# An fp32 instead of a split bf16 triangular inverse in the RWKV heads, with three seams of the program rearranged

## Chip, cores and metric

One core of a Trainium2 chip runs the whole program in one launch. The metric is the time of the device in microseconds (us) of that core; the median of three runs counts.

## What is computed

Two transformer blocks on 512 tokens of width 1024. The part at stake is the second block's RWKV-7 time mix: 16 heads of 64 channels, a recurrence over 512 tokens, then a norm per head, a bonus term and a gate.

```python
def step(state, inp):
    r_t, w_t, k_t, v_t, a_t, b_t = inp
    sa = jnp.einsum('bhvk,bhk->bhv', state, a_t)
    state = (state * w_t[:, :, None, :] + sa[..., None] * b_t[:, :, None, :]
             + v_t[..., None] * k_t[:, :, None, :])
    return state, jnp.einsum('bhvk,bhk->bhv', state, r_t)
...
mean = jnp.mean(y, axis=-1, keepdims=True)
var = jnp.mean(jnp.square(y - mean), axis=-1, keepdims=True)
y = ((y - mean) * lax.rsqrt(var + GN_EPS)).reshape(B, S, RWKV_DIM)
y = y * ln_w.astype(f32) + ln_b.astype(f32)
...
return (y * g.astype(f32)).astype(z.dtype)
```

The second block also takes `z_gate = h @ w_in[...]` for two branch gates and multiplies the other branch's output (NSA attention) by `w_branch_nsa`. In the first block, `x + mixed @ w_out` is followed by an RMS norm and the product with `peer_wq`.

## The kernel before

**The heads' stage** (`rwkv_heads`) works on pairs of heads, `i` from 0 to 7, in chunks of 128 tokens (four chunks, two heads: eight 128x128 triangular systems a pair). For each pair it inverts the eight unit triangular matrices by doubling: `lt` is the strictly lower gram, `first` the blocks of two, and then six levels `s` of `lx` (off-diagonal gram times inverse so far), `between` (its eviction), `xlx` (inverse times that, added into the PSUM banks of the inverse and of its transpose) and `grown` (the eviction of the changed blocks). All operands of these matmuls are pairs of bf16 numbers, high and low: `W3` the inverses, `LT` and `LTm` the gram and its masked copies, `RQ` the between part, `rhs` the right side in the chain. A product is three bf16 matmuls into one bank (`passes`). Every eviction is a copy of the high half by ScalarE (`*_high`) and, behind it, a subtraction by VectorE for the low half (`*_low`).

Each engine has its own hand-written order. In it the inverse of pair `i` stands beside the preparation of pair `i+1` (`keys`, `decay_in`, `rate`, `norm`, `spread`, `decays`), the grams of pair `i` (`gram`, `turn_*`), the chunk-by-chunk chain of pair `i-1` (`rhs`, `u`, `state`, `y`) and the head norm of pair `i-2` (`centre`, `variance`, `over_deviation`, `affine`, `add_bonus`, `gated`, `low_part`). On TensorE, `dense(3)` stands between the two steps of each level as filler: bf16 passes of 512 columns (L3215) for the branch gates' logits, three products (high and low) each. After pair 7's inverse, its chain of twelve parts runs with `dense(16)` behind each part for the NSA branch, and `finish(7)` does the last norm on all 512 tokens at once. Semaphores are counted per name (`RwkvSteps`, `RW_NAMES`).

**Ahead of the stage** stands `nsa_out_to_parts`, which splits the NSA output into high and low tiles and stores both, 1 MB each, when all eight columns of tiles are done. Then `rwkv_squash` is a block of its own: SP (the DMA queue) loads three low-rank tiles and the tables, ScalarE applies tanh and sigmoid. Blocks end with a barrier of all engines. Only then does `rwkv_heads` load `z_pair`, spill x (2 MB) and load the first gate weights.

**Gate weights' splitting** (`GateParts`) lies in an early stage, the product with `w_out` (chunks 0 and 1) and `peer_wq` (chunks 2 to 5) by `stream_product`. Sixteen pieces of the second block's gate weights are loaded, copied to bf16 by ScalarE (L2030), completed by GpSimd (L2034) and stored by SP (L2039). Three raw buffers and two output buffers are in turn. `beside_chunk(c)` says which pieces ScalarE takes behind the high half (L444) of chunk `c`; that high half also needs the previous chunk but one to be multiplied. After chunk 1 comes an RMS norm between chunks (`NormBetween`), each tile of which TensorE turns (L246).

Of the kernel before, what the change touches and what calls it, by code (L numbers as in the profile page):

```python
# [26 lines left out]
P = 128  # L27
D = 1024
S = 512
# [1970 lines left out]
class GateParts:  # L2000
# [119 lines left out]
def rwkv_squash(k, z, tables):  # L2120

    landed, squashed = k.sem("z_low_rank_landed"), k.sem("z_low_rank_squashed")
    with k.nc.Block() as block:
        @block.sync
        def _(sp):
            for n in range(RZ - 3 * KD):
                rows = min(P, RW_COLS - (3 * KD + n) * P)
                sp.dma_start(z[0:rows, n, :], k.dram["z"][3 * KD + n, 0:rows]).then_inc(landed, 16)
            tables.load(k, sp)

        @block.scalar
        def _(act):
            act.wait_ge(landed, 16 * (RZ - 3 * KD))
            act.activation(z[0:64, 0, :], z[0:64, 0, :], ACT.Tanh)
            act.activation(z[:, 1, :], z[:, 1, :], ACT.Sigmoid)
            act.activation(z[0:32, 2, :], z[0:32, 2, :], ACT.Sigmoid).then_inc(squashed, 1)
            act.wait_ge(squashed, 1)


# [4 lines left out]
def rwkv_names():  # L2144

    chain_tensor, chain_scalar, chain_vector = [], [], []
    for c in CHUNKS:
        more = c + 1 < NT
        chain_tensor += [f"rhs{c}", f"u{c}"] + ([f"state{c + 1}"] if more else []) + [f"y{c}"]
        chain_scalar += [f"rhs_high{c}", f"u{c}"] + ([f"decayed{c + 1}"] if 1 <= c + 1 < NT - 1 else []) + [f"y{c}"]  # L2150
        chain_vector += [f"rhs{c}"] + ([f"state{c + 1}"] if more else [])
# [15 lines left out]
            "scalar": ["lt0", "lt1", "x00", "x01"] + [n for s in LEVELS for n in (f"between{s}", f"grown{s}0", f"grown{s}1")],  # L2167
            "vector": ["lt0", "lt1", "first", "mask1", "x00", "x01"]
                      + [n for s in LEVELS for n in [f"between{s}"] + ([f"mask{s + 1}"] if s < STAGES - 2 else [])
                         + [f"grown{s}0", f"grown{s}1"]],  # L2170
# [7 lines left out]
            "tensor": ["y_turned"],  # L2178
        },
# [69 lines left out]
def rwkv_heads(k, low_z, oh, ol, tables, shared, nsa_out):  # L2249
# [10 lines left out]
    with ExitStack() as stage:  # L2260
# [4 lines left out]
        masks = sb("level_masks_16", [P, STAGES - 2, P], BF16)  # L2265
# [33 lines left out]
        raw = LTm[:].rearrange("p s h l m t -> p (s h l m t)").bitcast(F32).rearrange("p (n d c) -> p n d c", n=2, c=P)  # L2299
# [20 lines left out]
        def changed(h, slot, b, l):  # L2320
# [4 lines left out]
            inner = bass.AP(W3[:].tensor, W3[:].offset + h * 3072 + l * 1536 + slot * 512 + first, [[6144, P]] + dims)  # L2325
# [3 lines left out]
        def last_grown(h, slot, l):  # L2329

            rows = slice(0, HALF)
            inner = W3[rows, h, l, xt_at(slot)].rearrange("p m (two b) -> p m two b", two=2)[:, :, 1, :]
# [3 lines left out]
        def between_parts(s, l):  # L2336
# [3 lines left out]
            out = RQ[rows, s % 2, :, l].rearrange("p h m (n two b) -> p h (m n) two b", two=2, b=b)[:, :, :, 0, :]  # L2340
# [3 lines left out]
        def passes(left, right):  # L2344

            return [(left(0), right(0)), (left(0), right(1)), (left(1), right(0))]

        loaded = tables.loaded
        z_landed = [k.sem(f"rw_z_landed{n}") for n in range(2)]
# [8 lines left out]
        cleared, cleared_late, eyed, masked = [k.sem(f"rw_{n}") for n in ("cleared", "cleared_late", "eye_ready", "masks_ready")]  # L2358
# [3 lines left out]
        with nc.Block() as block:  # L2362
            @block.sync
            def _(sp):
# [63 lines left out]
            def _(pool):  # L2428
# [5 lines left out]
                pool.memset(eye[:, 1], 0.0).then_inc(cleared, 1)  # L2434
                pool.memset(G2[0], 0.0).then_inc(cleared, 1)

                def start_inverse(i):
                    steps.begin("invert", i)
                    if i == 0:
                        pool.wait_ge(eyed, 1)  # L2440
                    steps.wait("chain", "tensor", i - 2, f"u{NCH - 1}")
                    steps.done("invert", pool.tensor_copy(W3[:, :, :, xt_at(i % 2)].rearrange("p h l m t -> p h l (m t)"),
                                                          eye[:].rearrange("p l m t -> p l (m t)").unsqueeze(1).to_broadcast(
                                                              [P, 2, 2, NCH * P])), "eye")
# [53 lines left out]
            def _(dve):  # L2498
# [3 lines left out]
                dve.tensor_copy(masks[:], tables.levels[:]).then_inc(masked, 1)  # L2502
                dve.tensor_copy(eye[:, 0], k.ident[:].unsqueeze(1).to_broadcast([P, NCH, P])).then_inc(eyed, 1)
# [73 lines left out]
                def low_of_gram(i):  # L2577
                    steps.begin("invert", i)
                    for h in range(2):
                        steps.wait("invert", "scalar", i, f"lt{h}")  # L2580
                        invert(dve.tensor_tensor(LT[:, h, 1], by_chunk(ps[:, bank_xt(h, i % 2), :]), LT[:, h, 0], ALU.subtract),
                               f"lt{h}", hold=h == 1)
                    steps.wait("invert", "gpsimd", i, "eye")
                    mark(0)
                    out = W3[:, :, :, xt_at(i % 2)].rearrange("p h l m (e two) -> p (h l) m e two", two=2)[:, :, :, :, 1]
                    src = LT[:].rearrange("p h l m (e two) -> p (h l) m e two", two=2)[:, :, :, :, 1]
                    mask = pair[:].unsqueeze(1).unsqueeze(1).to_broadcast([P, 4, NCH, HALF])
# [3 lines left out]
                def masked_gram(i, s):  # L2591
                    if s == 1 and i == 0:
                        dve.wait_ge(masked, 1)
# [4 lines left out]
                    invert(dve.tensor_tensor(LTm[:, s % 2].rearrange("p h l m t -> p (h l m) t"),  # L2598
                                             LT[:].rearrange("p h l m t -> p (h l m) t"),
                                             masks[:, s - 1, :].unsqueeze(1).to_broadcast([P, 4 * NCH, P]), ALU.mult), f"mask{s}")  # L2600

                def first_low(i):
                    for h in range(2):
                        steps.wait("invert", "scalar", i, f"x0{h}")
                        invert(dve.tensor_tensor(W3[:, h, 1, 1], by_chunk(ps[:, bank_x(h, i % 2), :]), W3[:, h, 0, 1], ALU.subtract),
                               f"x0{h}")
# [83 lines left out]
                for i in range(KD):  # L2690
# [53 lines left out]
                    if more:  # L2744
                        low_of_gram(i + 1)
# [1538 lines left out]
```

## Time and profile before

| | us |
|---|---|
| median of three runs | 3048.85 |
| lowest, highest | 3046.53, 3050.88 |
| the profiled execution | 3045.99 |
| its span in the trace | 3044.2 |
| TensorE, VectorE, ScalarE, GpSimd busy | 2761.3, 2143.8, 1238.6, 936.7 |
| first load of the heads' stage to the next stage's first load | 1991.88 to 2574.42 |

The profiled execution is 2.86 us under the median and 1.8 us longer than its span. PE is TensorE's matmuls, PEld its weight loads, DVE VectorE, ACT ScalarE, POOL GpSimd, SPq the DMA queue's issues. Matmuls are pipelined, so that the length of one is a latency; the distance between starts tells what it costs. PEclk is the granted clock of TensorE, 1.00 for 2.4 GHz and 0.50 for 1.2 GHz.

### The profile page before, as it was taken

The numbers are of one execution on the slowest core, as the hardware profiler recorded it, in microseconds if no ns is written. First come the engines' busy times: TensorE is split into PE (matmuls) and PEld (weight loads), VectorE is DVE, ScalarE is ACT, GpSimd is POOL, SyncE is SP. The second block draws the span as 40 slices with busy tenths as digits, with TensorE's granted clock in tenths as the row PEclk, the third lists the DMA queues.
The fourth block names the chain that finished last, engine by engine and source line by source line (L and its number), as shares of the span: only waits on it lengthen the run. The fifth ranks groups of instructions, "written<-read, shape, count | busy, mean of one in ns | idle before, by whom it ended". The sixth has DMA issues, their size and how long they took to land. (4 is left out here: it accounts for less than half of the span.)

```text
span 3044.2 us, 53724 instructions
## 1 busy us (share of the span) xinstructions
PE 2761.3 (91%) x20933; PEld 1742.6 (57%) x21115; DVE 2143.8 (70%) x3855; ACT 1238.6 (41%) x2050; POOL 936.7 (31%) x563
## 2 busy tenths in 40 slices
PE   8896998978999999999979999958888887889998
PEld 4443455655677777777745566636766664344444
DVE  6793469998788888888866367746667762577743
ACT  4333334478333333333340367634444432343321
POOL 0762344510555555555410222132333321000000
PEclk9657999999999999999989999978999988999999
DMA  4006434567999999999743322031111113623221
GB/s 143 28 1 220 151 118 149 178 243 276 385 374 365 365 359 358 367 364 363 260 152 95 96 74 60 16 137 35 57 34 34 35 55 125 240 83 111 84 104 49
DMA packets 277672, 513.25 MB, mean 169 GB/s; under 512 B 19376, under 2 KB 166448, under 8 KB 275312
## 3 DMA queue, kind: packets, MB, share of 16 engines
q1 hardware_dynamic: 240624, 376.48, 36.4%
q0 software_dynamic: 36864, 134.23, 11.3%
q8 instruction: 125, 2.05, 0.3%
q14 instruction: 59, 0.48, 0.1%
HBM read 445.05 MB, written 65.60 MB: 168 GB/s over the span
## 5 line engine op out<-in xcount | busy, mean ns | idle before, releaser
L1829 PE MATMUL banks<-gated_lo,v_hi 128*128 128x384 bf16 (+2 forms) x1536 | 335.0, 273 | 0.0
L1829 PE MATMUL banks<-gated_hi,v_lo 128*128 128x384 bf16 (+2 forms) x1536 | 335.0, 273 | 0.0
L1829 PE MATMUL banks<-gated_hi,v_hi 128*128 128x384 bf16 (+2 forms) x1536 | 335.0, 273 | 0.0
L1667 POOL DMA_INDIRECT gathered_u<-in_u_rows,first_tile_rows x128 | 212.3, 1659 | 299.2 <-DVE gathered_dots L1775 157.2
L1672 POOL DMA_INDIRECT gathered_v<-in_v,first_tile_rows x128 | 175.3, 1370 | 201.6 <-DVE x_tokens L1767 181.8
L2470 POOL MEMSET between<- 128x2048 bf16 x48 | 86.7, 1805 | 320.5 <-PE banks L3151 320.5
L1829 PEld LDWEIGHTS banks<-gated_hi,v_hi 128*128 128x128 bf16 x1536 | 150.2, 98 | 55.6
L1816 PE MATMUL banks<-act_hi,u_hi 128*128 128x384 bf16 x512 | 168.1, 328 | 12.0 <-DVE u_lo L1753 12.0
L1737 ACT CAST gated_hi<-gated 128x384 bf16<-128x384 f32 x128 | 65.5, 512 | 253.0 <-DVE gated L1789 242.0
L1767 DVE SCALAR_TENSOR_TENSOR x_tokens<-gathered_v,gathered_weights,x_tokens 128x1024 f32<-128x1024 f32 x128 | 164.1, 1282 | 6.1 <-issue 1.8
L1187 PE MATMUL banks<-act_hi,early_u_hi 128*128 128x384 bf16 x512 | 168.3, 329 | 0.0
L1816 PE MATMUL banks<-act_lo,u_hi 128*128 128x384 bf16 x512 | 168.1, 328 | 0.0
L1187 PE MATMUL banks<-act_lo,early_u_hi 128*128 128x384 bf16 x512 | 168.0, 328 | 0.0
L1816 PE MATMUL banks<-act_hi,u_lo 128*128 128x384 bf16 x512 | 167.9, 328 | 0.0
L1187 PE MATMUL banks<-act_hi,early_u_lo 128*128 128x384 bf16 x512 | 167.9, 328 | 0.0
L1829 PEld LDWEIGHTS banks<-gated_hi,v_lo 128*128 128x128 bf16 x1536 | 139.5, 98 | 38.9
L1775 DVE CUSTOM_DVE_ANT_0 gathered_product<-gathered_u,first_tile_normed 128x1024 f32<-128x1024 f32 x128 | 156.0, 1219 | 4.8 <-DMA gathered_u<-in_u_rows,first_tile_rows 4.8
L480 DVE TENSOR_TENSOR late_w_lo<-late_raw,late_w_hi 128x4096 bf16<-128x4096 f32 (+1 forms) x20 | 86.3, 4315 | 101.6 <-ACT late_w_hi L444 101.6
L1171 POOL TENSOR_TENSOR early_u_lo<-shared_room,early_u_hi 128x1024 bf16<-128x1024 f32 x51 | 114.3, 2242 | 124.0 <-ACT early_u_hi L1199 124.0
L1829 PEld LDWEIGHTS banks<-gated_lo,v_hi 128*128 128x128 bf16 x1536 | 139.5, 98 | 22.3
L526 PE MATMUL banks<-act_hi,late_w_hi 128*128 128x512 bf16 x345 | 131.2, 380 | 1.0 <-DVE act_lo L265 0.6
L526 PE MATMUL banks<-act_lo,late_w_hi 128*128 128x512 bf16 x345 | 131.3, 380 | 0.4
(593 smaller groups left out, 7611.2 us busy)
## 6 DMA issues: line engine op xcount, KB each, us to landing
shared_room<-in_u SPq DMA_DIRECT2D x128, 512.0 KB, 3.9
shared_hi<-in_v SPq DMA_DIRECT2D x64, 512.0 KB
shared_lo<-in_v SPq DMA_DIRECT2D x64, 512.0 KB
gate_tables<-gate_piece SPq DMA_DIRECT2D x12, 2048.0 KB, 8.6
gate_group<-gate_tables SPq DMA_DIRECT2D x32, 768.0 KB
late_raw<-in_ffn_up SPq DMA_DIRECT2D x22, 1024.0 KB, 7.2
early_gelu<-early_gelu_columns SPq DMA_DIRECT2D x64, 192.0 KB, 1.9
gelu_early_rows<-early_gelu SPq DMA_DIRECT2D x32, 384.0 KB
```

Source lines behind the costliest of these rows:

```text
L480: dve.tensor_tensor(lo, raw, hi, ALU.subtract).then_inc(lo_done, 1)
L526: m = pe.matmul(bank(c, j), w[:, d, cols], x[:, d0 + d, :], **flags)
L1171: eng.tensor_tensor(self.ul[:, n], self.u_raw[:, i % 4], self.uh[:, n], ALU.subtract).then_inc(self.u_lo, 1)
L1187: ins = pe.matmul(self.k.ps[:, self.bank(i), 0:DT], u[:, i % EARLY_RING, d, :], x[:, d, P:], start=m == 0, stop=m == 3 * KD - 1)
L1667: pool.indirect_dma_start(gu[:, n % GROUP, :], None, u_table, bass.IndirectOffsetOnAxis(ap=rows.index[:, 0, n:n + 1], axis=0)).then_inc(gu ...
L1672: pool.indirect_dma_start(gv[:, n % GROUP, :], None, v_table, bass.IndirectOffsetOnAxis(ap=rows.index[:, 1, n:n + 1], axis=0)).then_inc(gv ...
L1737: act.copy(wh[:, j, :], gh[:, j % 2, :]).then_inc(w_hi, 1)
L1767: dve.scalar_tensor_tensor(k.x[:, 0, :], gv[:, j, :], wts[:, slot, j:j + 1], k.x[:, 0, :], ALU.mult, ALU.add).then_inc(added, 1)
L1775: dve.tensor_tensor_reduce(prod[:], gu[:, j, :], rows.first[:], 1.0, 0.0, ALU.mult, ALU.add, dots[:, slot, j:j + 1]).then_inc(dotted, 1)
L1816: m = pe.matmul(ps[:, SCORE_BANK + j, 0:DT], u[:, j, d, :], x[:, d, P:], start=(d == 0 and n == 0), stop=(d == KD - 1 and n == 2))
L1829: m = pe.matmul(ps[:, bank, to:to + width], v[:, j, cols], w[:, j, tok:tok + width], start=start and n == 0 and to == 0, stop=stop and n = ...
L2470: steps.done("invert", pool.memset(RQ[:, s % 2], 0.0), f"zero{s}")
```

## The change

1. The inverse is in fp32: `W3`, `LT`, `LTm`, `RQ` and `rhs` hold fp32 numbers, every triple of bf16 matmuls becomes one fp32 matmul, and each eviction is one copy. ScalarE evicts head 0 of the gram, of the first inverse and of `grown`, all of `between`, and `rhs`; VectorE evicts head 1. The bf16 copies of identity and masks are gone; a bf16 tile of zeros clears the bank.
2. `beside_chunk` gives two pieces each to chunks 1 and 2, three each to 3 and 4, six to 5.
3. `rwkv_squash` is gone. Its loads stand at the head of the heads' stage, the tables' loads behind pair 0's; ScalarE squashes there first.
4. The last pair's norm and output run chunk by chunk: `normed_chunk`, `out_chunk`, `squares_and_root`, `high_chunk`, `turn_chunk`.
5. The NSA output is stored in eight pieces of two tile columns.

```diff
-        return {1: range(0, 6), 3: range(6, 8), 4: range(8, 12), 5: range(12, self.count)}.get(c, ())
+        return {1: range(0, 2), 2: range(2, 4), 3: range(4, 7), 4: range(7, 10), 5: range(10, self.count)}.get(c, ())
...
-        W3 = sb("inverses", [P, 2, 2, 3, NCH, P], BF16)
-        LT = sb("low_t", [P, 2, 2, NCH, P], BF16)
-        LTm = sb("low_t_masked", [P, 2, 2, 2, NCH, P], BF16)
-        RQ = sb("between", [P, 2, 2, 2, NCH, P], BF16)
-        eye = sb("inv_start", [P, 2, NCH, P], BF16)
-        rhs = sb("rhs", [P, 2, P], BF16)
+        W3 = sb("inverses", [P, 2, 3, NCH, P])
+        LT = sb("low_t", [P, 2, NCH, P])
+        LTm = sb("low_t_masked", [P, 2, 2, NCH, P])
+        RQ = sb("between", [P, 2, 2, NCH, P])
+        zeros = sb("bank_zeros", [P, S], BF16)
+        rhs = sb("rhs", [P, P])
...
+                for n in range(RZ - 3 * KD):
+                    rows = min(P, RW_COLS - (3 * KD + n) * P)
+                    sp.dma_start(low_z[0:rows, n, :], k.dram["z"][3 * KD + n, 0:rows]).then_inc(low_landed, 16)
                 load_pair(0)
+                tables.load(k, sp)
...
-                def between_low(i, s):
-                    steps.wait("invert", "scalar", i, f"between{s}")
-                    out, bank = between_parts(s, 1)
-                    high, _ = between_parts(s, 0)
-                    invert(dve.tensor_tensor(out, bank, high, ALU.subtract), f"between{s}")
...
+                def grown(i, s):
+                    steps.wait("invert", "tensor", i, f"xlx{s}1")
+                    out, bank = grown_parts(1, i, s)
+                    invert(dve.tensor_copy(out, bank), f"grown{s}1")
...
-                            for n, (one, other) in enumerate(passes(lambda l: left[:, h, l, m, :],
-                                                                    lambda l: blocks(W3[:, h, l, 1], b, 0)[:, m])):
-                                ins = pe.matmul(out, one, other, start=n == 0, stop=n == 2)
+                            ins = pe.matmul(out, left[rows, h, m, :], blocks(W3[rows, h, 1], b, 0)[:, m], start=True, stop=True)
...
-                                for one, other in passes(lambda l: W3[:, h, l, xt, m, :],
-                                                         lambda l: blocks(RQ[:, s % 2, h, l], b, 0)[:, m]):
-                                    pe.matmul(bank, one, other, start=False, stop=True, skip_group_check=True)
+                                pe.matmul(bank, W3[:, h, xt, m, :], blocks(RQ[:, s % 2, h], b, 0)[:, m],
+                                          start=False, stop=True, skip_group_check=True)
...
+                for c in CHUNKS:
+                    for part in range(max(1, 3 * c), 3 * c + 3):
+                        chain(KD - 1, part)
+                    normed_chunk(c)
+                    out_chunk(c)
...
+                    if part >= 3 and part % 3 == 0:
+                        turn_chunk(part // 3 - 1)
+                turn_chunk(NCH - 1)
...
-            for n, part in enumerate((hi, lo)):
-                sp.wait_ge((high, low)[n], KD)
-                sp.dma_start(k.dram["nsa_parts"][:, n], part[:]).then_inc(stored, 16)
-            sp.wait_ge(stored, 32)
+            for d in range(0, KD, 2):
+                for n, part in enumerate((hi, lo)):
+                    sp.wait_ge((high, low)[n], d + 2)
+                    sp.dma_start(k.dram["nsa_parts"][:, n, d:d + 2], part[:, d:d + 2, :]).then_inc(stored, 16)
+            sp.wait_ge(stored, 16 * KD)
```

TensorE, pair 0, level 1, before: `lx` (L3133), `decay_in` and `rate_in` of the next pair, dense passes (L3215), then the start of `xlx` (L3147, L3151).

```order
L3133 MATMUL banks<-inverses,low_t_masked 128x64 x24
L3007 MATMUL banks<-z_low_rank,low_rank_w 128x512
L3215 MATMUL banks<-act_hi,gates_w 128x512
L3215 MATMUL banks<-act_lo,gates_w 128x512
L3215 MATMUL banks<-act_hi,gates_w 128x512
L3011 MATMUL banks<-z_low_rank,low_rank_w 128x512
L3147 MATMUL banks<-between,inverses 128x32x2 x3
L3151 MATMUL banks<-inverses,between 128x32x2 x3
```

The same place in the changed kernel; the lines are 20 to 24 further down.

```order
L3155 MATMUL banks<-inverses,low_t_masked 128x64 x8
L3028 MATMUL banks<-z_low_rank,low_rank_w 128x512
L3235 MATMUL banks<-act_hi,gates_w 128x512
L3235 MATMUL banks<-act_lo,gates_w 128x512
L3235 MATMUL banks<-act_hi,gates_w 128x512
L3032 MATMUL banks<-z_low_rank,low_rank_w 128x512
L3167 MATMUL banks<-between,inverses 128x32x2
L3170 MATMUL banks<-inverses,between 128x32x2
```

The place in the row is the same; 24 bf16 matmuls become 8 fp32 ones, and three become one.

ScalarE in the w_out product, from the high half of chunk 1's weights to the first norm tile, before:

```order
L444 CAST w_out_w_hi<-w_out_raw 128x4096
L2030 CAST gate_parts<-gate_parts_raw 128x1024 x6
L444 CAST shared_hi<-shared_room 128x4096
L216 ACT_TABLE_LOAD
L216 ACTIVATE norm_stats<-one_a_row 128x1
L219 ACTIVATE peer_queries,norm_stats<-x_tokens 128x1024
```

and now:

```order
L444 CAST w_out_w_hi<-w_out_raw 128x4096
L2030 CAST gate_parts<-gate_parts_raw 128x1024 x2
L444 CAST shared_hi<-shared_room 128x4096
L2030 CAST gate_parts<-gate_parts_raw 128x1024 x2
L216 ACT_TABLE_LOAD
L216 ACTIVATE norm_stats<-one_a_row 128x1
L219 ACTIVATE peer_queries,norm_stats<-x_tokens 128x1024
```

Four of the six pieces left the place ahead of chunk 2's high half (`shared_hi`); two of them now stand behind it, ahead of the norm.

SP at the start of the heads' stage, before (L2123, L2124 and L2363 are the blocks' branches):

```order
L2124 UNCONDITIONAL_BRANCH
L2128 DMA z_low_rank<-z_columns 128x512 x2
L2128 DMA z_low_rank<-z_columns 32x512
L2246 DMA head_ones<-in_head_ones 128x128
L2246 DMA tri_masks<-in_tri_masks 128x256
L2246 DMA pair_mask<-in_pair_mask 128x64
L2246 DMA level_masks<-in_level_masks 128x640
L2123 UNCONDITIONAL_BRANCH
L2363 UNCONDITIONAL_BRANCH
L2372 DMA z_pair<-z_columns 128x512 x3
```

and now:

```order
L2381 DMA z_low_rank<-z_columns 128x512 x2
L2381 DMA z_low_rank<-z_columns 32x512
L2356 DMA z_pair<-z_columns 128x512 x3
L2361 DMA low_rank_w<-in_rwkv_w_2 64x128
L2361 DMA low_rank_w<-in_rwkv_a_2 64x128
L2361 DMA low_rank_w<-in_rwkv_g_2 128x128
L2361 DMA low_rank_w<-in_rwkv_g_2 32x128
L2230 DMA head_ones<-in_head_ones 128x128
L2230 DMA tri_masks<-in_tri_masks 128x256
L2230 DMA pair_mask<-in_pair_mask 128x64
L2230 DMA level_masks<-in_level_masks 128x640
L2384 DMA kept_x<-x_tokens 128x4x1024
```

One block's end and start are gone, and the tables moved behind pair 0's loads.

## Rows read from the trace of the kernel before

**Rows 1.** Windows: stretch, its length, busy PE, PEld, DVE, ACT, POOL, PEclk, DMA

```profile
2086.47:2448.11 361.64, 314.50 (x3971) 243.44 (x4017) 248.76 (x451) 171.93 (x350) 117.27 (x73) 0.94 0.12 37
2269.71:2331.61 61.90, 53.96 (x665) 42.17 (x671) 42.06 (x77) 28.48 (x58) 19.42 (x13) 0.92 0.12 38
2390.37:2448.11 57.74, 49.53 (x665) 37.91 (x671) 42.64 (x77) 28.86 (x59) 19.44 (x13) 1.00 0.06 20
```

**Rows 2.** TensorE's waits, 2036 to 2500 us: us in total, times, longest

```profile
PE banks L3015 <- DVE shared_room L2537: 11.0, 7, 2.0
...
PE banks L3011 <- ACT shared_room L2784: 6.6, 7, 1.1
...
PE banks L3215 <- DVE inverses L2621: 0.2, 1, 0.2
```

**Rows 3.** TensorE's timeline, end of a chain's y: start, us, line, form, count

```profile
2259.79 0.39 PE L3188 MATMUL banks<-state,r_dec 128*128 128x128 f32 x2
2260.01 0.33 PE L3191 MATMUL banks<-u_tokens,grams_t 128*128 128x64 f32 x2
2260.18 0.39 PE L3192 MATMUL banks<-bkv_tokens,grams_t 128*128 128x64 f32 x2
2260.41 0.39 PE L3191 MATMUL banks<-u_tokens,grams_t 128*128 128x64 f32 x2
2260.63 0.39 PE L3192 MATMUL banks<-bkv_tokens,grams_t 128*128 128x64 f32 x2
2260.85 0.25 PE L3147 MATMUL banks<-between,inverses 128*128 128x64 bf16 x3
...
2261.11 0.25 PE L3151 MATMUL banks<-inverses,between 128*128 128x64 bf16 x3
```

**Rows 4.** TensorE's timeline at a pair's start

```profile
2269.71 1.12 PE L2995 MATMUL banks<-z_low_rank,low_rank_w 128*128 128x512 f32 x2
2270.77 1.12 PE L2996 MATMUL banks<-z_low_rank,low_rank_w 32*128 32x512 f32 x2
...
2273.80 0.61 PE L3114 MATMUL banks<-inv_start,inverses 128*128 128x128 bf16 x8
...
2274.68 0.38 PE L3111 MATMUL banks<-inv_start 128*128 128x512 bf16 x1
```

**Rows 5.** Timeline in the w_out product; in brackets the idle time before

```profile
281.67 1.04 ACT L2030 CAST gate_parts<-gate_parts_raw 128x1024 bf16<-128x1024 f32 x1 [1.80 <-DMA gate_weight_parts<-gate_parts]
...
289.32 3.60 ACT L444 CAST shared_hi<-shared_room 128x4096 bf16<-128x4096 f32 x1
292.94 1.28 ACT L216 ACT_TABLE_LOAD   x1
...
298.01 1.06 ACT L219 ACTIVATE peer_queries<-x_tokens 128x1024 f32<-128x1024 f32 x1 [3.58 <-DVE x_tokens L2075]
...
300.70 1.97 PE L246 MATMUL banks<-ident,first_tile_normed 128*128 128x128 f32 x8 [16.41 <-DVE first_tile_normed L238]
```

**Rows 6.** Timeline at the heads' stage's start

```profile
1984.60 0.32 SPq L3939 DMA_DIRECT2D nsa_out_parts<-nsa_q_lo  x1
1991.88 1.27 SPq L2128 DMA_DIRECT2D z_low_rank<-z_columns  x3
...
1998.80 1.27 SPq L2372 DMA_DIRECT2D z_pair<-z_columns  x3
...
2011.47 0.10 PEld L3215 LDWEIGHTS banks<-act_hi,gates_w 128*128 128x128 bf16 x1 [1.53 <-DMA gates_w<-gate_weight_parts]
```

**Rows 7.** Timeline at the heads' stage's end

```profile
2565.97 0.63 ACT L2874 ACTIVATE y_squares<-x_tokens 128x512 f32<-128x512 f32 x1
...
2572.55 0.69 DVE L2679 TENSOR_TENSOR shared_lo<-heads_out,shared_hi 128x512 bf16<-128x512 f32 x1 [0.68 <-ACT shared_hi L2882]
```

**Rows 8.** TensorE's timeline, at half clock

```profile
2251.01 0.95 PE L3172 MATMUL banks<-bkv_tokens,grams_t 128*128 128x64 f32 x4
2251.76 0.37 PE L3147 MATMUL banks<-between,inverses 128*128 128x64 bf16 x3
```

More of the change, by code:

```diff
@@ L2117 @@
 STAGES = 7
[L2120 to L2137, printed above, removed]
 LEVELS = range(1, STAGES)
@@ L2178, in rwkv_names @@
             "tensor": ["y_turned"],
+        },
+        "last": {
+            "scalar": [f"{n}{c}" for c in CHUNKS for n in ("squares", "gn_root", "out_hi")],
+            "vector": [n for c in CHUNKS for n in ("-", "-", f"centred{c}", "-", f"variance{c}", "-", f"normed{c}", "-", "-", f"out{c}", f"out_lo{c}")],
+            "tensor": [f"y_turned{c}" for c in CHUNKS],
         },
@@ L2626, in chain @@
                         steps.begin("chain", j)
-                    if what == 0:
-                        steps.wait("chain", "scalar", j, f"rhs_high{c}")
-                        steps.done("chain", dve.tensor_tensor(rhs[:, 1, :], ps[:, CHAIN, 0:P], rhs[:, 0, :], ALU.subtract), f"rhs{c}")
                     if what == 2 and c + 1 < NCH:
@@ L2855, in chain @@
                         steps.wait("chain", "tensor", j, f"rhs{c}")
-                        steps.done("chain", act.copy(rhs[:, 0, :], ps[:, CHAIN, 0:P]), f"rhs_high{c}")
+                        steps.done("chain", act.copy(rhs[:], ps[:, CHAIN, 0:P]), f"rhs{c}")
                     if what == 1:
@@ L2912, in _ @@
                     gate(i)
-                    first_high(i)
+                    first_inverse(i)
                     if more:
@@ L2917, in _ @@
                     for s in LEVELS:
[L2918 removed]
+                        between(i, s)
                         if s == 1:
@@ L2966, in outs, with squares_and_root, high_chunk @@
                             branch_high(p + 2 - 2 * KD)
+                def squares_and_root(c):
+                    if c == 0:
+                        steps.begin("last", 0)
+                    two = slice(2 * c, 2 * c + 2)
+                    steps.wait("last", "vector", 0, f"centred{c}")
+                    steps.done("last", act.activation(ysq[:, c, :], yc[:, c, :], ACT.Square), f"squares{c}")
+                    steps.wait("last", "vector", 0, f"variance{c}")
+                    steps.done("last", act.activation(gn[:, 4, two], gn[:, 3, two], ACT.Sqrt), f"gn_root{c}")
+                def high_chunk(c):
+                    cols = slice(c * P, (c + 1) * P)
+                    steps.wait("last", "vector", 0, f"out{c}")
+                    steps.done("last", act.copy(oh[:, KD - 1, cols], o[:, cols]), f"out_hi{c}")
                 for part in range(3 * NCH):
@@ L2971, in _ @@
                     outs(part)
-                finish(KD - 1)
+                    c, what = divmod(part, 3)
+                    if what == 2:
+                        squares_and_root(c)
+                    if what == 1 and c >= 1:
+                        high_chunk(c - 1)
+                high_chunk(NCH - 1)
             @block.tensor
@@ L3097, in low_gram @@
                     steps.wait("first", "vector", i, "at")
+                    steps.wait("invert", "scalar", i - 1, f"grown{STAGES - 1}0")
                     steps.wait("invert", "vector", i - 1, f"grown{STAGES - 1}1")
@@ L3138, in xlx @@
                     xt = xt_at(slot)
-                    steps.wait("invert", "vector", i, f"between{s}")
+                    steps.wait("invert", "scalar", i, f"between{s}")
                     for h in range(2):
@@ L3161, in chain @@
                         steps.begin("chain", j)
+                        steps.wait("invert", "scalar", j, f"grown{STAGES - 1}0")
                         steps.wait("invert", "vector", j, f"grown{STAGES - 1}1")
@@ L3175, in chain @@
                     if what == 1:
-                        steps.wait("chain", "vector", j, f"rhs{c}")
+                        steps.wait("chain", "scalar", j, f"rhs{c}")
                         for h, rows in heads:
-                            for n, (one, other) in enumerate(passes(lambda l: W3[:, h, l, xt, c, :], lambda l: rhs[:, l, rows])):
-                                ins = pe.matmul(ps[:, CHAIN, P + h * HD:P + (h + 1) * HD], one, other, start=n == 0, stop=n == 2)
+                            ins = pe.matmul(ps[:, CHAIN, P + h * HD:P + (h + 1) * HD], W3[:, h, xt, c, :], rhs[:, rows], start=True, stop=True)
                         steps.done("chain", ins, f"u{c}")
@@ L3273, in _, with turn_chunk @@
                         low_gram(i + 1)
+                def turn_chunk(c):
+                    if c == 0:
+                        steps.begin("last", 0)
+                        steps.wait("finish", "vector", KD - 2, "out")
+                    else:
+                        steps.wait("last", "vector", 0, f"out{c - 1}")
+                    steps.wait("last", "vector", 0, f"normed{c}")
+                    steps.done("last", pe.transpose(ps[:, SMALL, c * P:(c + 1) * P], yc[:, c, :], k.ident[:]), f"y_turned{c}")
                 for part in range(3 * NCH):
```

201 lines of the change are left out of this document (105 added, 96 removed).

## The prediction

> **What bounds the kernel now.** I read the windows cut at the pair boundaries first, then TensorE's list of waits, then its timeline, and last the three seams outside the pairs.
>
> The heads' stage handles eight pairs of heads. A pair begins with the gate's matmul (L2995), and six whole pairs lie between its starts at 2086.47 and 2448.11: 361.64 us, 60.3 a pair, with TensorE busy for 314.50 (87%), VectorE for 69% and ScalarE for 48% [rows 1]. So TensorE is near its bound and the others are not. The pair that ran wholly at granted clock 1.00 took 57.74 us, the one at 0.92 took 61.90 [rows 1]: a shift of TensorE's clock shows in the pair's length, which is the mark of an engine that sets the pace. TensorE's idle time is 47 us over six pairs, 7.9 a pair. The list of waits (2036 to 2500 us, 7.75 pairs) says whom it waits for: mostly VectorE, from 11.0 us (the turn of k_dec) down to 0.2 in twelve rows, 38.9 us together, 5.0 a pair; ScalarE 13.9 us in three rows, of which the largest is 6.6 [rows 2]. VectorE is late because the low half of each fp32 number is subtracted there behind ScalarE's copy of the high half.
>
> **The inverse's matmuls: the term that decides.** Three bf16 matmuls (high by high, high by low, low by high) become one fp32 matmul. The program counts per pair 48 such triples in `lx`, 88 in `xlx` (sixteen on each of five levels, eight on the last) and 8 in the chain's `u`: 144. What a triple costs is seen at clock 1.00 from start to start: three triples go from 2260.85 to 2261.11, 0.087 us each [rows 3]. What an fp32 matmul with 64 columns costs is in the same rows, since the chain's y sums are exactly that form: L3191 at 2260.41, L3192 at 2260.63, the next at 2260.85, so 0.22 us each; one that follows a wider matmul took 0.17 (2260.01 to 2260.18) [rows 3]. The durations in those rows (0.39, 0.25) are latencies and overlap; only starts give throughput. I take 0.22, since a run of equal matmuls is what `lx` and `xlx` are, and keep 0.17 as the low bound. The price is 144 x (0.22 - 0.087) = 19.2 us a pair.
>
> The trace shows two weight loads and two matmuls for each fp32 matmul, and 64 columns cost as much as 128 (L3188, 2259.79 to 2260.01, also 0.22): loading the weights sets the time. The Trainium skill, "TensorE: Matmul & The Clock Gate", section "Weight-path perf modes", speaks against this change: its fast weight load works on 128 weights only if they are not FP32. By that page's load time, columns over 1.2 GHz, two loads would be about 213 ns; the trace agrees, with 220.
>
> `first_inverse`: per head now one bf16 clearing matmul, eight 128-column and two 512-column bf16 matmuls, 2273.80 to 2274.68 for the last ten, 0.88 us [rows 4]. After: four fp32 of 128 columns, 4 x 0.22, and one of 512 columns at 1.06 (L2995 to L2996) [rows 4]. That is 0.88 + 1.06 - 0.88 = +1.06 a head, **2.1 a pair**. Sum: 21.3 us of TensorE work a pair, in front of which only 7.9 us of idle time stand. It can't hide.
>
> **What is given back.** VectorE loses per pair all six low parts of `between`, half of its twelve `grown` operations, half of the first inverse and of the grams, and four subtractions in the chain; ScalarE loses half of its `grown` copies. So the waits for VectorE shrink, though not to nothing: after `spread` VectorE must still do one product of 512 columns before k_dec is turned, under three dense passes of filler. I take 4.0 of the 5.0 us. ScalarE's waits (1.8 a pair) stand on its table loads and stay. Fewer gaps also mean fewer falls of the clock: the mean pair is 60.3 - 57.7 = 2.5 us above the one at 1.00, and I take half of that back, 1.3. The masks, now 1024 fp32 instead of 2048 bf16 numbers, lie on VectorE a whole `xlx` ahead of the `lx` that reads them; if that cover went, `lx` would wait, and that is part of rival C. Net: 21.3 - 4.0 - 1.3 = 16.0 a pair, **+128 us** for eight (the last `u` lies in the tail). Ends: at 0.17 a matmul (12.0 + 2.1), all 5.0 and 2.5 given back, 6.6 x 8 = +53; at 0.22, nothing given back and the added work at clock 0.92, 22.8 x 8 = +182.
>
> **Gate weights' splitting.** In chunk 1 of the w_out product ScalarE copies six gate parts ahead of the high half of chunk 2's weights; from the third on each part waits for a store; the fourth is copied at 281.67, and after two more the weights' copy (L444) starts at 289.32. After it come VectorE's low half, the x_tokens sum, ScalarE's squares at 298.01 and the turned tile at 300.70, in front of which TensorE sat idle 16.41 us [rows 5]. With two parts ahead, L444 can start when chunk 0's last bank is done, about 274 (300.70 less the gap of 16.41 and less chunk 1's first 48 passes, 0.21 each for 512 columns at 2.4 GHz); parts 2 and 3 then follow and still wait for their stores. The fourth part, at 281.67 here, ends near 282.7; the table load and its first use (1.28 and 0.20 us) follow, so squares start near 284.2 and the turn 2.69 us later: **-13.8 us**. Chunk 5 gets six parts, five store round trips of some 3.3 us (289.32 less 281.67, less one copy of 1.04, is two), while TensorE still has nearly eight banks of 24 passes ahead of it; if that cover were gone it would wait at the block's end. Bounds: 0, and -16.4.
>
> **Start of the stage.** The low-rank tiles had a block of their own: SP loads them at 1991.88, the next block's first load is issued at 1998.80 [rows 6]. Now z_pair follows at once and the tables behind it. ScalarE's squashing keeps its place, and pair 0's first matmul comes up to 6.9 us earlier, but the dense passes wait for their weights (L3215 at 2011.47 <- DMA [rows 6]), which queue behind 2 MB of spilled x. Of the 6.9 us between the two first loads, SP's issues of the tiles (1.27 us for three) and of four tables (at that rate 1.7) stay ahead of them. I take **-4** (0 to -7). The store of the split NSA output starts earlier, in pieces of two; it was issued at 1984.60 and the next block began at 1991.88 [rows 6]. I take **-3** (0 to -5).
>
> **Tail.** After the last y, ScalarE's squares stand behind its last gates_out and start at 2565.97; out_lo starts at 2572.55; each step covers 512 columns [rows 7]. By chunks only the last quarter of each step stays: the squares-to-out_lo stretch is 6.6 us here [rows 7], and with a quarter of the columns, but whole semaphore steps and short operations as before, I put it at half: **-3.5** (0 to -4.5). The added waits of TensorE for a normed chunk stand behind 16 dense passes.
>
> Sum: +128 - 13.8 - 4 - 3 - 3.5 = +103.7 on the profiled execution's 3045.99. The median is 3048.85, so 3152.6.
>
> **The rivals.**
> *A. fp32 matmuls are paid by columns, not by weight loads* (the other side). For it: L2995's 512 columns took 1.06 us, 0.13 for 64. Then a pair adds 144 x 0.044 + 2.1 - 4.0 - 1.3 = +3.1, in all +25 against -24.3: 3050. It turns faster below 0.13 a matmul. Against it: rows 3, same form, 0.22. By the Trainium skill, the same page's "Back-to-back issue gap" and the four passes that "FP8 and Floating Point Precision", "TensorE Precision Notes", gives for true FP32, four times 64 columns would take about 117 ns, and the estimate would be 3035. 6%: half of it same, half faster.
> *B. The long fp32 stretches pull the clock down.* At half clock two fp32 matmuls took 0.75 us (2251.01 to 2251.76 [rows 8]). If all ran so: 144 x 0.288 + 2.1 - 4.0 = 39.6 a pair, +317: 3341. Against it: the fp32 runs of rows 3 and 4 kept the full clock, 1.06 us of them back to back in one matmul and 0.84 us in four. 4%.
> *C. The waits stay*, only on another row (ScalarE alone behind a longer matmul run, `between` now under no cover): +5.3 x 8 = 42: 3195. 15%.
> *D. The gate split moves the stall instead of ending it*, because chunk 2's weights or the stores land late: 3166. 10%.
> *Forecast*: 65%.
>
> Range: from 3095, about half way to the low bound of the pairs' term (+53), to 3205, which takes in C and the forecast's unknown clock; A, B and the far ends are left out. A difference of 0.2% is about what a measurement of this kernel can tell from none. Slower by more: 94%; within: 3%; faster: 3%.
>
> **What would show it.** A pair of 76 us, TensorE busy over 93% in it; fp32 `xlx` starts 0.22 us apart; the wait for k_dec's turn under 0.5 us each; the turned tile near 287 us with a gap under 4 us; out_lo some 3.5 us nearer to the last dense pass. The prediction is wrong if `xlx` starts are 0.13 apart, if the clock's tenths fall within the pairs, or if the pair stays below 68 us.

## The result and the profile after

The changed kernel takes 3176.98 us (median of four runs, 3163.55 to 3187.64); the kernel before took 3049.86 in its four runs of the same comparison. The ratio is 1.0409, with a 95% interval of 1.0362 to 1.0455. The profiled execution took 3178.0 us against 3045.99, 132.0 us more; 103.7 was predicted.

The rows below answer to those of before. First the pairs, cut at the starts of the gate's matmul (L3016 now), as in [rows 1]: two single pairs and the six whole ones.

```profile
2156.19:2232.34 76.15, 73.77 (x528) 61.53 (x526) 33.81 (x59) 25.15 (x51) 12.68 (x13) 0.96 0.11 34
2310.12:2399.57 89.45, 88.10 (x529) 74.40 (x527) 33.87 (x59) 24.80 (x50) 12.70 (x13) 0.79 0.08 26
2080.88:2566.79 485.91, 473.92 (x3155) 397.74 (x3153) 197.59 (x343) 150.15 (x302) 76.99 (x74) 0.89 0.09 27
```

The columns are those of [rows 1]: stretch, its length, busy TensorE, its weight loads, VectorE, ScalarE, GpSimd, then the granted clock. Six pairs take 485.91 us, 81.0 a pair instead of 60.3. TensorE is busy for 97.5% of it, VectorE for 41% (69% before). But two pairs with the same work (528 and 529 matmuls in the records) differ by 13.3 us, and with them the clock: 0.96 and 0.79.

TensorE's waits from 2010 to 2640 us (us in total, times, longest), which answer to [rows 2]:

```profile
PE banks L3032 <- ACT shared_room L2790: 6.6, 7, 1.0
PE banks L3061 <- ACT kk_norms L2804: 3.9, 5, 0.8
...
PE banks L3036 <- DVE shared_room L2520: 0.9, 4, 0.2
```

The wait for k_dec's turn fell from 11.0 us to 0.9, and all of VectorE's waits together from 38.9 to 2.1. ScalarE's remain, above all the one ahead of `rate_in` (L3032), once in each of seven pairs.

That wait, and what stands behind it, in TensorE's timeline of the pair that took 89.45 us (start, us, line, operands, count, and in brackets the idle time ahead):

```profile
2320.41 1.12 PE L3028 MATMUL banks<-z_low_rank,low_rank_w 64*128 64x512 f32 x2
2321.46 0.39 PE L3235 MATMUL banks<-act_hi,gates_w 128*128 128x512 bf16 x1
2321.69 0.38 PE L3235 MATMUL banks<-act_lo,gates_w 128*128 128x512 bf16 x1
2321.91 0.38 PE L3235 MATMUL banks<-act_hi,gates_w 128*128 128x512 bf16 x1
2323.23 1.12 PE L3032 MATMUL banks<-z_low_rank,low_rank_w 64*128 64x512 f32 x2 [0.95 <-ACT shared_room L2790]
2324.28 0.66 PE L3193 MATMUL banks<-bkv_tokens,x_tokens 128*128 128x64 f32 x4
2324.78 0.39 PE L3167 MATMUL banks<-between,inverses 128*128 128x64 f32 x2
2325.01 0.39 PE L3170 MATMUL banks<-inverses,between 128*128 128x64 f32 x2
2325.23 0.38 PE L3167 MATMUL banks<-between,inverses 128*128 128x64 f32 x2
2325.45 0.56 PE L3170 MATMUL banks<-inverses,between 128*128 128x64 f32 x2
2325.81 0.63 PE L3167 MATMUL banks<-between,inverses 128*128 128x64 f32 x2
2326.24 0.63 PE L3170 MATMUL banks<-inverses,between 128*128 128x64 f32 x2
```

`xlx` starts stand 0.22 us apart (2324.78, 2325.01, 2325.23, 2325.45), and from 2325.8 on 0.43 apart. The same stretch by windows of half a microsecond, TensorE alone (stretch, length, busy time, granted clock; the last two columns are DMA), and the end of it 38 us later:

```profile
2322.50:2323.00 0.50, 0.00 (x0) 1.00 0.00 0
...
2325.00:2325.50 0.50, 0.50 (x7) 1.00 0.00 0
2325.50:2326.00 0.50, 0.50 (x5) 0.51 0.00 0
...
2363.00:2363.50 0.50, 0.50 (x6) 0.94 0.00 0
2363.50:2364.00 0.50, 0.50 (x7) 1.00 0.00 0
```

The clock goes to 0.50 (1.2 GHz) some 2.3 us after the idle 0.95 us, and comes back at 2363, with TensorE busy all the while. Such a stretch at 0.50 is called a fall here; I summed them over the stage. Each of the six whole pairs has one fall, each 1 to 3 us behind this gap, and they last 6.8, 6.8, 10.2, 37.5, 10.2 and 37.5 us, together 109.2 us. Before, the six pairs of [rows 1] had seven falls, the longest 6.8 us, together 41.0. If half of that time is lost to a busy TensorE, it is 54.6 against 20.5 us: 9.1 a pair against 3.4. That is an estimate; the lengths of the pairs give 8.1 and 2.5 ("Why the prediction was right" below).

The seams outside the pairs. ScalarE, VectorE and TensorE in the w_out product, for [rows 5]:

```profile
275.16 3.61 ACT L444 CAST shared_hi<-shared_room 128x4096 bf16<-128x4096 f32 x1 [8.92 <-PE banks L528]
...
281.87 1.05 ACT L2030 CAST gate_parts<-gate_parts_raw 128x1024 bf16<-128x1024 f32 x1 [1.74 <-DMA gate_weight_parts<-gate_parts]
282.93 1.28 ACT L216 ACT_TABLE_LOAD   x1
...
287.89 1.97 PE L246 MATMUL banks<-ident,first_tile_normed 128*128 128x128 f32 x8 [2.47 <-DVE first_tile_normed L238]
```

The gap ahead of the turned tile is 2.47 us instead of 16.41. The queue at the start of the heads' stage, for [rows 6]:

```profile
1969.91 0.32 SPq L3970 DMA_DIRECT2D nsa_out_parts<-nsa_q_lo  x1
1973.91 1.27 SPq L2381 DMA_DIRECT2D z_low_rank<-z_columns  x3
1975.23 1.37 SPq L2356 DMA_DIRECT2D z_pair<-z_columns  x3
```

And the end of the stage, for [rows 7], with one of TensorE's three waits for a normed chunk ahead of it:

```profile
2691.58 0.30 PE L3301 MATMUL banks<-ident,x_tokens 128*128 128x128 f32 x1 [0.63 <-DVE x_tokens L2742]
...
2696.62 3.62 PE L3235 MATMUL banks<-shared_room,gates_w 128*128 128x512 bf16 x16
...
2704.26 0.29 DVE L2757 TENSOR_TENSOR shared_lo<-heads_out,shared_hi 128x128 bf16<-128x128 f32 x1 [0.36 <-ACT shared_hi L2982]
2705.74 0.39 SPq L176 DMA_DIRECT2D late_raw<-in_w_branch_rwkv  x1
```

Between the marks common to both traces the 132.0 us divide like this:

| stretch | before | after | change | predicted |
|---|---|---|---|---|
| up to the first product behind the norm (VectorE's copy L2102 at 330.19, 316.33) | | | -13.9 | -13.8 |
| from there to the stage's first load (1991.88, 1973.91) | | | -4.1 | -3 |
| first load to the first gate matmul | 39.1 | 36.2 | -2.9 | -4 |
| first gate matmul to the first pass for the NSA branch (8 inverses, 7 chains) | 478.7 | 630.1 | +151.4 | +128 for these two |
| last chain beside the NSA passes | 52.2 | 56.5 | +4.3 | |
| last dense passes to the next stage's first load | 12.6 | 9.1 | -3.5 | -3.5 |
| the rest | 469.8 | 470.5 | +0.7 | 0 |

The four stretches outside the pairs and the last chain came to -24.4, against -24.3 predicted. One part of the change costs time where the table doesn't show it: 1.9 us of the last chain's +4.3 are TensorE's three new waits for a normed chunk, so that the tail gave back 1.6 rather than 3.5. The miss is the pairs.

### The profile page after: what moved, and what is told of

It is laid out like the page before. It is cut to its first block and busy times, and to the rows that moved or that the text cites. A ratio compares the mean times of both kernels' runs of the same rounds, so it can differ in the third digit from the quotient of the medians.

```text
span 3176.2 us, 51424 instructions
## 1 busy us (share of the span) xinstructions
PE 2965.5 (93%) x19963; PEld 1932.6 (61%) x19963; DVE 2086.2 (66%) x3742; ACT 1208.4 (38%) x1995; POOL 884.4 (28%) x563
## 5 line engine op out<-in xcount | busy, mean ns | idle before, releaser
L2455 POOL MEMSET between<- 128x1024 f32 x48 | 45.7, 952 | 516.1 <-PE banks L3170 516.1
L2589 DVE COPY inverses<-banks 128x512 f32<-128x512 f32 (+1 forms) x48 | 31.0, 647 | 228.5 <-PE banks L3170 228.5
L3170 PE MATMUL banks<-inverses,between 128*128 128x64 f32 x768 | 155.4, 300 | 0.0
## 6 DMA issues: line engine op xcount, KB each, us to landing
shared_hi<-in_v SPq DMA_DIRECT2D x64, 512.0 KB, 13.1
```

What stands on the lines that cost most here:

```text
L3170: ins = pe.matmul(bank, RQ[:, s % 2, h, m, :], blocks(W3[:, h, xt], b, 1)[:, m], start=False, stop=True, skip_group_check=True)
```

## Experiments

The kernel before ran beside the experiments on their own chips, with medians of 3054 to 3056 us, some 5 us above the 3049.86 of the comparison above; ratios are to those runs. The changed kernel did not run there, so a difference to it in us has some 5 us of doubt. Falls are those of one execution, the profiled one.

**The fp32 inverse alone.** Part 1 of the change on the kernel before; `beside_chunk`, `rwkv_squash`, the last `finish` and the NSA store as before.

> The kernel before with the fp32 inverse alone; gate parts, low-rank tiles' block, last norm and NSA store as before. Theory 1 (the record's price of a matmul holds, the clock was mis-sized): the pairs from the first gate matmul to the first NSA pass took 151 us more in the changed kernel than before (630.05 against 478.69), 66 us of stretches at half clock grew to some 128. So +151 on 3049.9: 3201. Rival (the seams and the inverse disturb each other, the excess over the recorded +128 comes from the seams): 3178. Half-clock stretches of 6.8 to 38 us once in each pair should be in this trace too by theory 1.

3193.8 us (3184.38 to 3197.56), ratio 1.0454 (1.0422 to 1.0485): +139 us. That lies half way between theory 1 (+151) and the rival (+128), and the interval, +129 to +148, holds neither, so the time doesn't decide. The profiled execution shows the mechanism without the seams: one fall in each of the six pairs from 2093 to 2573, of 23.9, 6.8, 10.2, 6.8, 10.2 and 37.5 us.

**The seams alone**, with the old inverse. Parts 2 to 5 of the change; in the last chain VectorE's low half of `rhs` is put ahead of the chunk's output, and the identity's bf16 copy ahead of the tables.

```diff
...
                     normed_chunk(c)
+                    if c + 1 < NCH:
+                        chain(KD - 1, 3 * c + 3)
                     out_chunk(c)
...
```

> The kernel before with the four seams (gate parts spread, low-rank tiles squashed in the heads' stage, last norm by chunks, NSA store in eight pieces) and the old bf16 inverse. Theory 1: the offsets read in the changed kernel's trace carry over: -13.9 gate parts, -4.1 store, -2.9 start of the stage, -3.5 end of the tail, +2.3 for TensorE's waits for a normed chunk and its turns: -22, 3028. The record's sum was -24.3: 3026. Rival (the heads' stage was ahead of nothing and gives the gain back, because the gate weights land later or the clock falls more often): 3040 or more.

3034.73 us (3026.81 to 3040.53), ratio 0.9936 (0.9909 to 0.9962): -20 us. The seams keep their gain by themselves. Its profiled execution isn't free of what the rival named: six whole pairs have fourteen falls, together 78.5 us, against seven and 41.0 in the kernel before.

**The gate parts alone.** One line of the change, part 2.

> The kernel before with the gate parts' splitting spread over the chunks, alone. By the record -13.8; by the rows of the changed kernel (high half of chunk 2's weights at 275.16, turned tile 13.9 us earlier) -13.9: ratio 0.9955 of the kernel before on the same chip. Rival D (the stall only moves): ratio 0.999 to 1.001.

3031.63 us (3024.95 to 3040.48), ratio 0.9927 (0.9908 to 0.9946), -22 us with an interval from -28 to -16. Rival D falls. The stage's first load is issued at 1975.33 in this trace, 16.6 us ahead of [rows 6], and the whole profiled execution is 13.1 us shorter than that of before. The interval leaves out 13.9, and no run shows where the excess comes from. This one line brings as much as all the seams together did (-20), within the intervals; the others are seen only in the stretches of the table.

**One idle stretch filled.** In level 1, where 0.95 us was idle ahead of `rate_in`, there are now six dense passes and the chain's first part.

```diff
-DENSE_AT = [6] + [3] * 12
+DENSE_AT = [6, 6, 0] + [3] * 10
...
-                        dense(3)
+                        dense(DENSE_AT[2 * s - 1])
+                        if s == 1 and chained:
+                            chain(i - 1, 0)
                         if s == 1 and more:
                             rate_in(i + 1)
...
-                        if chained:
+                        if chained and s > 1:
                             chain(i - 1, 2 * s - 2)
...
-                        dense(3)
+                        dense(DENSE_AT[2 * s])
```

> The changed kernel, with the one long idle stretch of TensorE in each pair filled: in level 1 six dense passes and the chain's first part stand between decay_in and rate_in instead of three passes, and none behind xlx. Theory G (the idle time of 0.95 us in front of rate_in, 2 us ahead of each fall of the clock, is its cause): the six whole pairs lose 54.6 us to half clock (109.2 us of it), the first some 8; these falls go, and the gaps with them (6.6), less up to 3 for a wait that may come ahead of the second lx: 3177 - 54.6 - 8 - 6.6 + 3 = 3111, and the pairs' granted clock 1.00. Rival W (the long stretches of fp32 matmuls with 64 columns pull the clock down by themselves): the falls stay, only the gap's 6.6 can go, 3170 to 3177.

3116.29 us, 61 under the changed kernel where theory G expected 66. Four of the five runs lie between 3115.35 and 3120.24; the profiled one took 3132.28. Its windows, for three of its pairs:

```profile
2151.26:2233.90 82.64, 81.43 (x528) 68.87 (x526) 33.87 (x59) 25.25 (x51) 13.09 (x13) 0.86 0.10 31
2233.90:2305.70 71.80, 70.37 (x528) 58.70 (x526) 33.70 (x59) 25.25 (x51) 13.09 (x13) 1.00 0.10 27
2305.70:2377.51 71.81, 70.37 (x528) 58.70 (x526) 33.73 (x59) 24.67 (x50) 13.10 (x13) 1.00 0.10 34
```

Five of six pairs run at clock 1.00; rival W falls. In the first row a fall of 23.9 us is left. It begins at 2174.0, at the end of the other idle stretch of a pair, ahead of the first gram in level 2:

```profile
2174.16 2.04 PE L3061 MATMUL banks<-r_dec,b_dec 64*128 64x128 f32 x8 [0.80 <-ACT kk_norms L2804]
```

**Both idle stretches filled**: `DENSE_AT = [6, 6, 0, 6, 0] + [3] * 8`, three more passes ahead of that gram, none behind the second `xlx`.

> The changed kernel with two idle stretches of each pair filled: the one ahead of rate_in as before, and the one of 0.80 us ahead of the first gram in level 2 (kk_norms of ScalarE), by three more dense passes there and none behind the second xlx. Theory G: with the single gap filled one fall of 23.9 us was left in the profiled execution, right behind that second gap; it goes too, every run lies at 3112 or below (3116.3 less 0.65 x 7), and the pairs take 71.2 us each. Rival: the left fall had another cause, and runs of some 3127 still occur; or TensorE waits for grown ahead of the third lx and the time stays at 3116.

3108.77 us, all four runs from 3107.46 to 3109.09. No pair has a fall:

```profile
2071.02:2497.66 426.64, 418.37 (x3112) 351.91 (x3153) 197.15 (x343) 149.22 (x302) 79.09 (x74) 1.00 0.10 31
```

426.64 us for six pairs, 71.1 each. The runs of the changed kernel lay 24 us apart, these 1.6: the spread was the falls, and the longest of the changed kernel's runs (3187.64) has the lowest mean clock (0.928), the shortest (3163.55) the highest (0.936). Clock and gaps together cost the changed kernel 68 us.

**Part of the fp32 matmuls left out.** L3167 is issued on level 1 only, so the inverse is incomplete and the result with it.

```diff
-                            if s < STAGES - 1:
+                            if s == 1:
                                 bank = ps[:, bank_x(h, slot), cols]...
...
```

> The changed kernel without the xlx matmuls into the banks of the inverse itself on levels 2 to 5 (L3167; the ones into the transposed bank stay): 32 fp32 matmuls of 64 columns fewer in a pair, 256 in all, so that part of the inverse isn't computed. Priced by weight loads (0.22 each from start to start at full clock): -56 at constant clock, 3121, and more if half-clock stretches shorten (0.43 each there). Rival A, priced by columns (0.13): -33, 3144.

3123.55 us (3092.45 to 3127.09), -53. The falls were even longer in its profiled execution (27.3, 34.1, 34.1 and 37.5 us), but two pairs had none:

```profile
2224.25:2289.97 65.72, 63.35 (x464) 51.49 (x462) 33.81 (x59) 25.09 (x51) 13.11 (x13) 1.00 0.11 30
2452.94:2518.67 65.73, 63.35 (x465) 51.49 (x463) 33.78 (x59) 24.99 (x51) 13.10 (x13) 1.00 0.05 17
```

Against a pair of the complete inverse at clock 1.00 with the same gap (72.93 us, in "Filler in one piece" below) that is 7.2 us for 32 matmuls, 0.225 each. The price by columns, rival A's 0.13, falls. That the weight loads set it rests on the rows where 128 columns cost the same 0.22 as 64 (L3204 to L3208 in the last chain, 2667.95, 2668.17, 2668.39).

**Filler inside the long fp32 run.** The three passes behind `xlx` are put into it, one ahead of the third matrix of head 0 and one ahead of the first and the third of head 1; the gap stays.

> The changed kernel with its gap ahead of rate_in left, and the three dense passes that stood behind each xlx put inside it, one after each four matmuls or so. Theory L (a fall is set off by the gap, but lasts long because what follows is a long run of fp32 matmuls with 64 columns): the falls stay, but none of 20 to 38 us; the two of 37.6 shorten to some 7 to 10, which gives back 14 us each: 3150, less or more by what the lost cover ahead of the next lx costs (up to 0.6 a level, 5 levels, 8 pairs: 24). Rival N (what stands on TensorE doesn't matter for the length): falls of over 20 us still stand in two or three pairs, 3177 to 3200.

3197.46 us (3172.88 to 3207.32). The falls didn't get shorter: 20.5, 37.5, 17.1, 20.5, 20.5, 20.5, 37.5 and 3.4 us in the six pairs. Theory L falls as it was put. The edit moved more than it meant to: the gap ahead of `rate_in` grew from 0.95 to 1.16 us in five of the six pairs, and the four falls of 20.5 begin behind the other gap. The falls of 17.1 and 3.4 us begin behind neither; ahead of the first, 30 us ran at clock 1.00 with no idle stretch over 0.22 us:

```profile
2205.50:2235.50 30.00, 29.39 (x241) 1.00 0.17 51
2236.00:2253.00 17.00, 16.65 (x59) 0.50 0.01 3
```

**Filler in one piece.** `DENSE_AT = [6, 3, 6] + [3] * 9 + [0]`: six passes behind the first `xlx`, none behind the last; the gap stays.

> The changed kernel with its gap ahead of rate_in left, and six dense passes in a row instead of three behind the first xlx, taken from behind the last one. In the changed kernel two falls ended right behind the turn and the three dense passes after the first xlx, at 22 to 25 us of the pair, and the two that did not ended only at 53; with the passes spread through xlx they lasted 17 to 38 us. Theory R (a fall, once there, ends when TensorE gets a stretch of wide matmuls back to back): with six in a row none lasts beyond some 12 us, the two of 37.6 lose 14 us less each: 3150, and the runs lie closer together. Rival N (the length doesn't hang on that): falls over 17 us in two or more pairs, median 3170 to 3185. Up to 0.65 a pair can be lost at the end of the pair, where the cover is gone.

3174.46 us (3166.58 to 3193.96), the time of the changed kernel. The six pairs show falls of 10.2, 44.4, 6.8 and 20.5 (both in one pair), and 10.2 us, so theory R falls too. The other two pairs have none (72.93 us, and 74.40 with one more wait of 1.31 us), though the gap is there:

```profile
2427.76 1.12 PE L3032 MATMUL banks<-z_low_rank,low_rank_w 64*128 64x512 f32 x2 [0.95 <-ACT shared_room L2790]
```

```profile
2157.99:2251.25 93.26, 91.13 (x528) 75.77 (x526) 33.93 (x59) 25.52 (x51) 12.69 (x13) 0.76 0.09 28
2414.65:2487.58 72.93, 70.55 (x528) 58.59 (x527) 33.82 (x59) 25.31 (x51) 13.14 (x13) 1.00 0.12 36
```

The same work and the same gap give 93.26 or 72.93 us. So a gap doesn't always make a fall, and two falls of "Filler inside the long fp32 run" show that one can come without it.

Laid side by side, the traces of the six fp32 kernels with a gap left say more than each alone. Of their falls within six whole pairs, all but those two begin at one of the two gaps, and the place goes with the length:

| begins | falls | last, us | end, us from the pair's start |
|---|---|---|---|
| 1.5 to 2.9 us behind the gap ahead of `rate_in` | 11 | 6.8 or 10.2 | 22 to 26 |
| 0.2 to 2.4 us behind the same gap | 9 | 34.1 to 44.4 | 49 to 58 |
| at the gap ahead of the first gram, or up to 1.4 us behind it | 8 | 20.5 to 27.3 | 45 to 52 |

No fall ends between 26 and 44 us of a pair. What holds the clock down until then, and what ends a fall early in eleven cases, no run shows. (The expectation above counts two early ends in the changed kernel; there are four.)

**The best of it.** The seams with the old inverse, the first idle stretch filled, and the last norm's turns one part of the chain later (`part % 3 == 1`).

> The four seams with the old bf16 inverse, and two more edits: the idle stretch ahead of rate_in filled as in the run with the gap filled (six dense passes and the chain's first part ahead of it, no passes behind the first xlx), and the last norm's turns one part of the chain later. Theory G carried over to bf16: the gap (4.6 us over six pairs) goes, but the other gaps of the bf16 kernel (10 to 12 us of waits for VectorE ahead of k_dec's turn, 17 for the grams) stay and the clock still falls behind them; the wait ahead of the second lx grows by up to 0.65 a pair: -2 to 0 for the pairs, -1.9 for the turns: 3031 against 3034.7 of the seams alone. Rival: the gap ahead of rate_in is behind most falls here too: then 30 us of the half-clock loss go, 3005 to 3015.

3028.05 us (3023.4 to 3031.72), ratio 0.9917 (0.9897 to 0.9938). It is faster than both kernels; over the seams alone it gains 7 us by the medians, which the intervals don't separate. The rival falls: ten falls of 3.4 to 10.2 us stay in the six pairs from 2060 to 2431, six of them behind waits for VectorE and four behind the second of ScalarE's gaps (0.77 us here). In bf16 TensorE idles in more places than the one that was filled; a bf16 kernel with both of ScalarE's gaps filled was not run.

## Why the prediction was right, and where its size was off

- **The sign and the range** held: 3177 lies in 3095 to 3205. The sign was earned by the matmul's price. That the range held owes something to luck: it was drawn so high to take in rival C (waits that stay), and what filled that room was the clock.
- **The price of an fp32 matmul** held: 0.22 us read from [rows 3], 0.22 in the trace after, 0.225 by leaving 32 out. So did the triple's 0.087. `first_inverse` was put 0.3 us too high: both heads took 3.93 us (2314.00 to 2317.93) after, 2.18 before (2394.25 to 2396.43), +1.75 a pair instead of 2.1. The term that was off is the fp32 matmul of 512 columns, put at 1.06: from its start to the next it took 0.86 here (2315.11 to 2315.97), though the one in L3016 still takes 1.06.
- **What VectorE's waits give back** was put too low, 4.0 of 5.0. At clock 1.00 a pair grew from 57.74 to 72.93 us, +15.2 (the second is the pair of "Filler in one piece", since the changed kernel's trace has no pair at 1.00; it carries a gap of each kind and the same fp32 work). TensorE's busy time in it grew by 21.0 (49.53 to 70.55), and its idle time fell from 8.2 to 2.4, so some 5.8 came back.
- **The clock is the step that failed.** "Fewer gaps also mean fewer falls of the clock ... I take half of that back, 1.3." The gaps did become fewer, but the two that stand on ScalarE stayed, as the prediction itself said, and the falls behind them lasted longer (18.2 us a pair in place of 6.8). The mean pair lies 81.0 - 72.9 = 8.1 us above one at clock 1.00, against 2.5 before: +5.6 instead of -1.3. Together 15.2 + 5.6 = 20.8 a pair, measured 20.7. Two misses partly cancelled in the 16.0 forecast: the work net of waits came 2.1 lower than its 17.3, the clock 6.9 higher than its -1.3. The six whole pairs grew by 124.3 us instead of 96; the first and the last together by 27.1 instead of 32 (the last has no next pair, so no `rate_in`, no gap ahead of it and no fall until TensorE waits 6.43 us for the NSA weights behind it), and the last chain by 4.3: that is the miss of 28. With both gaps filled the kernel takes 3109 us, on the other side of the forecast.
- **Rival B** had the place but not the cause. It let the fp32 stretches pull the clock down by themselves at a price of 317 us (380 by the same sum with the 0.43 measured at half clock); the run with both gaps filled keeps all those stretches of the six whole pairs at clock 1.00. What is true of it: in the six fp32 kernels with a gap left, falls within the whole pairs last up to 44.4 us, in the four bf16 kernels never over 10.2. Whether the fp32 matmuls keep the clock down once it is down is suggested by that and shown by no run; the two attempts to shorten the falls failed.
- **Its own marks**: pairs of 76 us were read in two of six; the mark "clock's tenths fall within the pairs" came true and pointed at the failed step.
- **Rival C** (waits stay) is out: 14.3 us of waits are left in the stage. **Rival D** is out by the gate parts alone.
- **The tail** came to -3.5, but "The added waits of TensorE for a normed chunk stand behind 16 dense passes" was wrong: three of 0.63 us are in the trace, since ScalarE's squares stand behind its copies of the gates and of the NSA weights.

By the Trainium skill, "TensorE: Matmul & The Clock Gate", section "A second HAM failure mode: psum-queue depth-cycling", short and frequent idles between groups of matmuls can make the clock swing between its two levels. The traces agree in kind, with fewer idles than the page's "frequently" suggests: 0.95 and 0.80 us, once each in a pair of 81 us, stand ahead of all but two of the falls in the whole fp32 pairs, and filling them ended the swings.

## What to carry to other kernels

When an engine that sets the pace gets more work, don't book fewer clock falls for fewer gaps: look which gaps remain, since here a pair lost 8 us to the half clock that followed its gaps, against 1.5 us of idle in them. Fill such a gap with work that is there anyway; it also takes the spread out of the runs (24 us to 1.6). A term that shows at clock 1.00 and one that comes from the clock are read apart: compare stretches of granted clock 1.00 first, then sum the time at 0.50.

And one fp32 matmul with few columns is no bargain against three bf16 ones: 0.22 us against 0.087, as long as TensorE and not the evictions is the bound.

## What was not expected of the hardware

- A fall once there can last 37.5 us with TensorE busy throughout (44.4 in one run, busy for 43.6 of it); the longest within the whole pairs of the bf16 kernels was 10.2.
- The falls of the fp32 pairs come in three groups of length, and the middle one (20.5 to 27.3 us) only at the second gap of a pair.
- The same instructions with the same idle stretch took 72.93 or 93.26 us in one execution.
- At half clock an fp32 matmul of 64 columns starts every 0.43 us, not the 0.375 that I read from [rows 8].
- With filler spread through `xlx`, two falls began with no idle stretch of note ahead of them (17.1 and 3.4 us).
